# Memory weights' remainders and norm gain moved off GpSimd, first tiles' differences cut in two, new static order

## The edit

GpSimd loses everything that follows the split tiles of `w_in`. The product with the memory's gain goes to ScalarE as eight activations of 128x256; the remainders `mem_lo` (two of 128x1024) and of the memory's weights (sixteen of 128x1024) go to VectorE; ScalarE still rounds those weights. VectorE's sum of squares becomes three additions in place of one strided reduction. GpSimd's remainders of the split tiles are made in pieces of 128x256, two for each wait that TensorE makes. Order, tile order and loads are new; every chain has the same stages.

```diff
 TILE_ORDER = (
-    ... ('cv', 0, 'glu'), ('s', 0, 'gate'),
-    ('cv', 0, 'gate'), ('cv', 1, 'glu'), ('cv', 1, 'gate'), ('rw', 0, 'gate'), ('s', 1, 'gate'), ...
+    ... ('cv', 0, 'glu'), ('cv', 0, 'gate'),
+    ('cv', 1, 'glu'), ('s', 0, 'gate'), ('rw', 0, 'gate'), ('cv', 1, 'gate'), ('s', 1, 'gate'), ...
 MERGE = (
-    'p11 a p9 a2 p3 a p6 a2 ...
-    'c g2 p2 g p g p g2 p4 g p2 c g2 c p g2 p2 b2 g b2 g m b c b2 w b2 c b m g m b2 m2 b c m3 g c b c m w b g w c2 b '
-    'c p3 g p3 c h p2 w p3 h c p4 b p w h p2 c2 p4 h p2 w p5 c p4 c p5 h w h p2 c2 p3 c p2 h p h p w p4 c2 p2 h p h w '
-    'p h b c p h b p5 h p w p h p2 h p h2 p4 c p4 w h2 c p w p c p h p2 h p c h p3 w p c p9 h p3 z w2 p16 z w p5 z p2 '
-    'z p2 z p z3 p z3 p5 z6 ')
+    'a p20 a2 p a p9 a2 ...
+    'p c p7 c p3 g b c2 p3 b2 p2 b g p3 g p g p g p g p3 c p g2 p2 g2 p2 g2 p3 c p g c g c p3 g p2 b g2 b2 g b2 g b2 '
+    'g m b4 m b g m c m2 w b m4 w2 h3 b p8 w p16 h p4 h w h p3 w p8 h w p3 h p5 h w p h p5 h w c p2 h p b p3 b p4 h p '
+    'h p2 h2 p w h p c p4 w p5 h2 c p h w p c p h w p2 h c h p11 c p3 w z p2 z p8 z p2 z p w p3 w z3 p2 z p2 z2 p2 z '
+    'p10 z6 ')
-LOADS = "L2 S2 L S2 L5 S L4 S L3 S L3 S L2 S L M2 O3 L O L8 X L4 E"
+LOADS = "L3 S2 L3 S L5 S L3 S3 L3 S L2 S L2 M2 O4 L9 X L4 E"
...
         @block.gpsimd
-                    done(pool, nc.gpsimd.tensor_tensor(lo, wraw[:, q], hi.bitcast(F32), ALU.subtract), "w_split")
-            pool.wait_ge(sem("mem_sq"), 1)
-            gain = c0("mg", 0, KT).unsqueeze(2).broadcast_to([P, KT, M])
-            done(pool, nc.gpsimd.tensor_tensor(mem_raw, mem_raw, gain, ALU.mult), "mem_gained")
-            def mlo(q):
-                ...
-            def mws(*a):
-                ...
-            run({"mlo": mlo, "mws": mws})
+                    for n in range(2):
+                        k = slice(2 * n, 2 * n + 2)
+                        done(pool, nc.gpsimd.tensor_tensor(lo[:, k], wraw[:, q, k], hi[:, k].bitcast(F32), ALU.subtract),
+                             "w_split" if n else "w_piece")
...
         @block.scalar
             def msq():
                 act.wait_ge(sem("mem_loaded"), 32)
                 done(act, av(mem_sq, mem_raw, ACT.Square), "mem_sq")
+                for k in range(KT):
+                    done(act, av(mem_raw[:, k, :], mem_raw[:, k, :], ACT.Identity, scale=c0("mg", k)), "mem_gained")
...
         @block.vector
             def msum():
                 dve.wait_ge(sem("mem_sq"), 1)
-                ok(V.tensor_reduce(mem_sum, mem_sq.rearrange("p k m -> p m k"), AX.X, ADD), "mem_sum")
+                for n in (4, 2, 1):
+                    to, of = mem_sq[:, 0:n, :], mem_sq[:, n:2 * n, :]
+                    if n > 1:
+                        tt(to, to, of, ADD)
+                    else:
+                        tt(mem_sum, mem_sq[:, 0, :], mem_sq[:, 1, :], ADD, "mem_sum")
             def mnorm(q):
-                dve.wait_ge(sem("mem_gained"), 1)
+                dve.wait_ge(sem("mem_gained"), KT)
                 ...
+            def mlo(q):
+                half = slice(q * KT // 2, (q + 1) * KT // 2)
+                dve.wait_ge(sem("mem_hi"), q + 1)
+                tt(mem_lo[:, half, :], mem_raw[:, half, :], mem_hi[:, half, :].bitcast(F32), SUB, "mem_lo")
+            def mws(*a):
+                kind, part = tuple(a[:-1]), a[-1]
+                e = split_slot(kind, part)
+                dve.wait_ge(sem("mw_hi"), mem_parts.index((kind, part)) + 1)
+                tt(wlo[:, e], loose[:, raw_slot(kind, part)], whi[:, e].bitcast(F32), SUB, "mw_split")
```

More of the change, by code:

```diff
@@ L832, in _ @@
                     done(pool, nc.gpsimd.tensor_scalar(hi, wraw[:, q], 1.0, 1.0, ALU.mult, ALU.mult), "w_hi")
-                    done(pool, nc.gpsimd.tensor_tensor(lo, wraw[:, q], hi.bitcast(F32), ALU.subtract), "w_split")
-            pool.wait_ge(sem("mem_sq"), 1)
-            gain = c0("mg", 0, KT).unsqueeze(2).broadcast_to([P, KT, M])
-            done(pool, nc.gpsimd.tensor_tensor(mem_raw, mem_raw, gain, ALU.mult), "mem_gained")
-            def mlo(q):
-                half = slice(q * KT // 2, (q + 1) * KT // 2)
-                pool.wait_ge(sem("mem_hi"), q + 1)
-                done(pool, nc.gpsimd.tensor_tensor(mem_lo[:, half, :], mem_raw[:, half, :], mem_hi[:, half, :].bitcast(F32), ALU.subtract), "mem_lo")
-            def mws(*a):
[L845 to L848, removed]
-            run({"mlo": mlo, "mws": mws})
+                    for n in range(2):
+                        k = slice(2 * n, 2 * n + 2)
+                        done(pool, nc.gpsimd.tensor_tensor(lo[:, k], wraw[:, q, k], hi[:, k].bitcast(F32), ALU.subtract),
+                             "w_split" if n else "w_piece")
         @block.tensor
@@ L2083, in fin @@
                 stt(rows[:, hs(1)], x2[:, hs(1)], stat[:, 82:83], gain_f[:, hs(1)], MUL, MUL, "out_ready1")
-            run({"derive": derive, "sx": sx, "own": own, "msum": msum, "mnorm": mnorm,
+            run({"derive": derive, "sx": sx, "own": own, "msum": msum, "mnorm": mnorm, "mlo": mlo, "mws": mws,
                  "proj": proj,
```

## What the kernel has to compute

```python
h = rms_norm(x, norm_mix);  p = h @ w_in                     # 1024 x 3904
y = concat([rwkv7(p_a), conformer_conv(p_b),                 # four mixers, each times silu of its gate
            hgrn2(p_c), stick_breaking(p_d)])
x = x + y @ w_out
hx = rms_norm(x, norm_xattn)
mn = rms_norm(mem, norm_mem)                                 # 256 rows of memory
x = x + softmax_attention(hx @ wq, mn @ wk, mn @ wv) @ wo
return rms_norm(x, norm_final)
```

## The kernel as it stood

| | before |
|---|---|
| time, median of 2 runs | 497.57 us (497.31 to 497.84) |
| profiled execution's own time | 487.08 us |
| its span, slowest core | 485.3 us (cores 481.3 to 485.3) |
| TensorE matmul busy | 418.7 us, 86% |
| VectorE busy | 272.8 us, 56% |
| ScalarE busy | 197.2 us, 41% |
| GpSimd busy | 108.3 us, 22% |
| DMA | 45.95 MB, mean 95 GB/s |
| chain that ended last, by engine | PE 58%, DVE 21%, ACT 11%, issue 4%, DMA 3% |

### Its profile

The page is one execution under the profiler, slowest core; times in us unless marked ns, Lnnn a source line. Parts: engine busy times, 40 slices in busy tenths (PEclk is TensorE's granted clock), DMA queues, the critical chain, the costliest instruction groups (busy, mean ns, idle before and its releaser), DMA issues.

```text
span 485.3 us, 11127 instructions; the slowest of 8 cores (481.3 to 485.3 us)
## 1 busy us (share of the span) xinstructions
PE 418.7 (86%) x4666; PEld 326.3 (67%) x4666; DVE 272.8 (56%) x489; ACT 197.2 (41%) x345; POOL 108.3 (22%) x74
## 2 busy tenths in 40 slices
PE   2999989999898998998759998996377589999995
PEld 0666858667787776577658787774277578669961
DVE  2991879879664334238754746565878773301212
ACT  3652046366763230047644126124348146413222
POOL 3940283100113000003300200000746444510000
PEclk9999979999999998999989999997569789999999
DMA  7890043200434000023402000006621435498001
GB/s 196 210 264 35 2 145 115 88 0 0 131 98 142 29 4 3 1 77 99 131 3 88 3 3 23 25 1 226 251 86 45 130 111 205 150 303 319 1 0 43
DMA packets 13009, 45.95 MB, mean 95 GB/s; under 512 B 1568, under 2 KB 1696, under 8 KB 11424
## 3 DMA queue, kind: packets, MB, share of 16 engines
q1 hardware_dynamic: 12960, 45.25, 29.2%
HBM read 44.72 MB, written 0.52 MB: 93 GB/s over the span
## 4 chain that ended last, share of the span: by engine, by line
PE 58%; DVE 21%; ACT 11%; issue 4%; DMA 3%; SPq 0%; DVEq 0%; ACTq 0%
ACT A L1380 8%; PE bank L920 7%; PE bank L922 6%; PE bank L921 6%; PE units L948 5%; DVE A L1682 4%; DVE cacc L1685 4%; PE units L1346 3%; PE units L1264 3%; PE bank L936 2%; PE bank L948 2%; DVE A L1685 2%; DVE A L2024 2%; PE bank L896 2%; DMA A<-in_x 2%
## 5 line engine op out<-in xcount | busy, mean ns | idle before, releaser
L920 PE MATMUL bank<-act_hi,whi 128*128 128x512 f32 x168 | 75.0, 446 | 0.0
L832 POOL TENSOR_SCALAR whi<-wraw 128x512 fp32r<-128x512 f32 x24 | 19.7, 821 | 216.9 <-DMA wraw<-in_w_tiles 117.0
L921 PE MATMUL bank<-act_lo,whi 128*128 128x512 f32 x168 | 67.4, 401 | 0.0
L922 PE MATMUL bank<-act_hi,wlo 128*128 128x512 f32 x168 | 67.3, 400 | 0.0
L1380 ACT ACTIVATE A<-A 128x64 f32<-128x64 f32 (+4 forms) x78 | 46.6, 597 | 35.7 <-DVE A L1682 17.2
L948 PE MATMUL units<-A 64*64 64x64 f32 x1568 | 42.9, 222 | 10.0 <-ACT A L1525 3.3
L948 PEld LDWEIGHTS units<-A 64*64 64x64 f32 x1568 | 38.0, 135 | 17.2 <-issue 10.9
L848 POOL TENSOR_TENSOR wlo<-loose,whi 128x1024 fp32r<-128x1024 f32 x16 | 39.8, 2488 | 43.8 <-ACT whi L1431 43.4
L936 PE MATMUL bank<-h_own,loose 128*128 128x128 f32 (+1 forms) x288 | 42.2, 289 | 2.9 <-issue 2.9
L920 PEld LDWEIGHTS bank<-act_hi,whi 128*128 128x128 f32 x168 | 32.5, 194 | 14.4 <-issue 5.2
L936 PEld LDWEIGHTS bank<-h_own,loose 128*128 128x128 f32 x288 | 36.9, 191 | 5.0 <-issue 3.9
(11 more groups left out here) (291 smaller groups left out, 798.9 us busy)
## 6 DMA issues: line engine op xcount, KB each, us to landing
loose<-in_w_tiles SPq DMA_DIRECT2D x34, 512.0 KB, 3.8
wraw<-in_w_tiles SPq DMA_DIRECT2D x24, 256.0 KB, 4.0
A<-in_x SPq DMA_DIRECT2D x8, 512.0 KB, 5.5
w_out_sb<-in_w_out SPq DMA_DIRECT2D x4, 1024.0 KB, 10.9
wq_sb<-in_wq SPq DMA_DIRECT2D x4, 1024.0 KB, 11.5
wo_sb<-in_wo SPq DMA_DIRECT2D x4, 1024.0 KB, 21.3
vals<-in_mem SPq DMA_DIRECT2D x2, 512.0 KB, 6.8
x<-in_own SPq DMA_DIRECT2D x1, 512.0 KB, 5.2
```

What stands on the lines that cost most here:

```text
L920: mm(bank, wh, act_hi[:, k, cols], start=k == 0, stop=False)
L921: mm(bank, wh, act_lo[:, k, cols], start=False, stop=False)
L922: ins = mm(bank, wl, act_hi[:, k, cols], start=False, stop=k == KT - 1)
```

## Measured

Run time went down by 3.2%.

| | before | after |
|---|---|---|
| time against the kernel before | 1 | 0.968 (95% interval 0.966 to 0.970) |
| median of all runs | 497.57 us in the two runs shown above, 493.03 us of 10 | 471.57 us of 11 |
| profiled execution's own time | 487.08 us | 471.19 us |
| its span | 485.3 us | 469.4 us |
| TensorE matmul busy | 418.7 us | 417.0 us |

The two runs of 497 us shown ahead of the prediction lie 2% above the fastest runs of the same kernel; the comparison leaves such slow runs out, and those that it uses lie near 487 us for the kernel before. So the change is worth 3.24%, some 15.8 us of 487.

The account below looks back on a forecast made before the run. The prediction took TensorE to bound most of the kernel. An 8 us earlier first memory matmul and some 2 us from the clock, less 3 us charged to VectorE, gave net 7 us: 490.5 us, range 484 to 499.

Parts of the forecast that it names:

- The first memory matmul, 8 us earlier: Memory's norm before that matmul: shorter sum, remainders on VectorE and fewer taps make it start 8 us earlier.
- The sum of squares: Memory's norm on VectorE: the reduction of 3.71 us becomes three additions of an estimated 2.3 us, 1.4 less.
- the remainders: Normed memory: two, 4.77 us on GpSimd, become two of 1.24 us on VectorE, the first overlapping the rounding: 2.5 less.
- a dozen taps placed earlier: Stretch before the first memory matmul: about a dozen fewer taps at 0.36 us and more, and fewer recurrence stages: 4 us less.
- off the path: Memory's weights: sixteen remainders at 2.34 us each on GpSimd lay off the path; on VectorE they add 20 us.
- 3 us charged after the first memory matmul: After 360 us: VectorE is not full, but HGRN's chain runs through it link by link; 3 us lost to added remainders.
- The 2 us that it gave to a higher TensorE clock: Around the first memory matmul: some 2 us gained from matmuls that leave the half clock.
- The way to the other side, 503 us: VectorE's order: sixteen remainders ahead of recurrence links and taps moved earlier delay TensorE; 8 us come back and 5 more.
- Cut pieces cost nothing on the path: GpSimd's split tiles: differences made in cut pieces should cost nothing on the path.

## Looking back

### Why the prediction was wrong

**Main cause of the outcome.** The kernel became 3.24% faster (15.8 us of 487) because GpSimd no longer runs 128x1024 instructions that read SBUF beside VectorE in the stage of the memory, together with a new order in which VectorE takes that work without standing still. Neither does it alone: the new order with the old assignment gave 0.992, the new assignment in the old order 1.031, and 0.994 once four stages were moved so that VectorE no longer stood at remainders that came too early in its queue. With two useless reading passes of 128x512 on GpSimd after each of thirteen roundings, the changed kernel lost 13.8 us again (ratio 0.996); with 42 us of passes that only write it lost nothing (0.968). What in the new order brings the remaining 2.6%, from 0.994 to 0.968, stays open.

**Direction and place: right; size: wrong.** The prediction said faster, by 7 us, to 490.5 us within 484 to 499, and put the gain between the memory's load and the output projection. The kernel took 471.57 us, and the saving was 15.8 us, more than twice the forecast. Part of the miss is the base of 497.57 us that it started from, 10.5 us above the 487 us with which the changed kernel compares. Moved down by these 10.5 us the range would still end at 473.5 us, above what was measured, so the base alone does not explain it.

**The first memory matmul, 8 us earlier: right within a microsecond, with other parts.** From the square of the memory to that matmul 20.9 us became 13.8 us. The sum of squares took 2.37 us, as estimated at 2.3; the remainders 2.48 for 4.77 us. The prediction took 4 us for a dozen taps placed earlier, at 0.36 us and more each. In fact six fewer lie there (seven before, one after), but three of the seven had been held up for 1.7 to 1.8 us each. It read a row of the chain, 2.17 us at VectorE's line of the taps, as time spent on taps; it was a single tap of 0.35 us that waited for GpSimd. So that the sum of the terms came near is partly luck. The new order alone brought this part to 17.8 us, the new assignment in the old order with four stages moved to 19.5, and both together to 13.8. That the stage started 3.8 us later was not foreseen.

**The failed step: GpSimd "off the path", and 3 us charged after the first memory matmul.** The prediction held that the sixteen remainders of 2.34 us each on GpSimd cost nothing there, so that moving 20 us of work to VectorE could only hurt. In place of 3 us lost, 12.8 us were won in that part (59.0 to 46.2 us); with the new assignment in the old order, four stages moved, 6.4 us were won there already (52.6). The 2 us that it gave to a higher TensorE clock cannot be told apart within the 12.8; the granted clock of that part rose from 0.89 to 0.96. GpSimd's remainders had cost VectorE 18.4 us of waiting in the stage: 20 taps at 934 ns in place of 352, and short operations of HGRN at 614 to 1011 ns in place of 226 to 352. VectorE gained more than it was given: it took over 22 us of remainders, and its busy time fell from 272.8 to 268.2 us. The sign stood in the trace before: taps of 128x128 at a mean of 561 ns, while the same operation on the larger 128x160 took 386 ns:

```profile
L1685 DVE SCALAR_TENSOR_TENSOR h_own<-A,chn 128x160 f32<-128x160 f32 x8 | 3.1, 386 | 0.3
```

**The way to the other side, 503 us, was real, but not in this order.** The prediction named VectorE standing at remainders ahead of the recurrence's links that TensorE waits for. With the new assignment in the old order the kernel took 501.7 us (ratio 1.031): one wait of 9.45 us at the first remainder and 5.9 us of TensorE waiting in the tail. With four stages moved in that order the ratio was 0.994. The new order has the first remainder behind the normalisation of the memory, and VectorE waits 2.8 us for roundings in the whole stage, against 14.6 us with the old order.

**The order by itself: little.** Alone it gave 0.8% (0.992). Assignment alone cost 3.1%, both together gained 3.2%. The two are no terms of a sum, which the prediction had made of them. Over the old order with four stages moved the new one wins another 2.6%. It has 3 taps in the stage where that one has 20, and 465 matmuls against 527, but which of its many differences brings the gain is not shown.

**Cut pieces cost nothing on the path: right.** GpSimd's differences left whole gave 0.966 against 0.968, inside both intervals. The 3.8 us that TensorE waits for a piece in the opening are made up before the stage of the memory, which starts at 340.6 us with the cut and at 340.2 without.

### What to carry to other kernels

Before calling GpSimd free, compare one VectorE form with two SBUF operands where GpSimd is busy and where it is idle; a short instruction that lasts as long as the GpSimd instruction beside it is waiting for it, and it is then GpSimd's reading time that has to go, more than its latency. When work moves from a side engine into the queue of an engine that runs a chain, move its place in the order as well: behind the last producer that may be late and ahead of any wait that has nothing to do with it. Assignment and order have to be judged together, as each alone can point the wrong way.

### What the runs showed of the hardware

- Held up by a GpSimd instruction that reads SBUF: `scalar_tensor_tensor` (0.35 to 2.15 us) and `tensor_tensor` (0.23 to 2.38 us), both with two SBUF operands, and also `tensor_scalar` of 128x1024 with one tensor as input (0.75 to 2.76 us with only the order changed). The Trainium skill, SBUF — State Buffer, section "Who interferes with whom", counts `tensor_scalar` in a two-port mode among those that can contend; the traces agree, and with memsets of 128x512 on GpSimd it was held up by these as well (0.75 to 0.97 us for 128x1024, 0.29 to 0.57 us for 128x128).
- Not held up: VectorE operations with an operand in PSUM (0.28 us both ways), and `scalar_tensor_tensor` and `tensor_tensor` with two SBUF inputs beside GpSimd's memsets. Of the strided reduction nothing is shown: in both kernels that have it (3.70 and 3.64 us) it ran beside GpSimd's product of 3.61 us.
- GpSimd pays too: a remainder of 128x1024 (`mem_lo`) took 2.34 us at best and 3.21 us where it started while VectorE's normalisation of 128x1024 was running (with only the order changed), and rounding a half tile of 128x512 took 0.62 us alone and 1.47 us in the opening, beside VectorE instructions of 128x1024 that took 1.5 to 1.8 us there.
- Cutting GpSimd's differences in two costs it time: 48 of 878 ns (42.1 us) in the changed kernel in place of 24 of 1,631 ns (39.2 us) in the kernel before.
